# A two-model chain in one kernel: another order for the attention heads of the second model

## The chip, the cores and the metric

The kernel runs on one core of a Trainium2 chip. The metric is the time of one execution on the device, in microseconds (us); lower is better.

## The reference, cut to what matters

A sequence of 512 tokens of width 1024 goes through a first model (a stick-breaking attention layer, an HGRN2 layer and two MLPs) and then through two layers of a second. The diff touches the second model alone. One layer of it:

```python
h = rms_norm(x, norm_g[l]) * (1.0 + scale) + shift
gq, gk, gv, glr, gz, dq, dk, dv, dz = split_columns(h @ w_in[l])
# GLA: 4 heads in 2 pairs; depthwise conv of 4 taps and silu on q, k, v; states over 8 chunks of 64 tokens
o_gla = rms_norm(gla(gq, gk, gv, glr)) * silu(gz)
# differential attention: 4 heads, two maps each, key width 64, value width 128, causal by chunks of 64
q, k = rms_norm(dq), rms_norm(dk)                  # per map
for each block of 128 queries:                     # 4 blocks; block j sees 128 * (j + 1) keys
    p = softmax(mask(q_block @ k.T))               # maps 0 and 1
    attn = p[0] - lam * p[1]
    o = attn @ v
o_diff = rms_norm(o) * (1 - lam_init) * silu(dz)
x = x + gate * (concat(o_gla, o_diff) @ w_out[l])
```

## The kernel before, in words

All activations lie transposed (features on the partitions, 512 tokens along a row). Every weight tile of 1024x128 comes in over the SP queue, is cut by ScalarE into a rounded part `w_hi` (line 205, `split_hi`) and by GpSimd into the rest `w_lo` (line 210, `split_lo`), one tile ahead of its use. A tile's product is 24 matmuls of 128x512 on TensorE (`gemm`, lines 222, 226 and 229), in two halves of 12, into one of two banks `ps_g`. The half `(T, 0)` of a tile may begin when the bank's last user, tile T-2, has been read: `reader(T-2)` names the semaphore and its count. For the q and k tiles of an attention head that is VectorE's normalising product (line 1583), for a v tile ScalarE's copy (line 1496), for a z tile, the gate, VectorE's last SiLU product (`evac3`, line 1538).

A layer has 29 tiles of w_in, numbered 0 to 28 (0 for the gate's rank, 1 to 6 and 7 to 12 for the GLA pairs g0 and g1, then four each for the attention heads d0 to d3: q, k, v, z), and 8 of w_out. Between the halves the other steps are strewn. A planner, `schedule()`, writes one list `STEPS`: for each half-tile the steps that follow it. `OWN` gives the steps that belong to the item whose tiles run, `BACK` those of the item before it, whose back half runs under the next item's tiles. Each of the engines walks the same list (`b2_pe`, `b2_act`, `b2_dve`, `b2_pool`) and issues its part of every step, in this order and with no other choice: what stands earlier in the list and waits holds up all that stands behind it on that engine.

The steps of a head: `evac 0` and `evac 1` square q and k on ScalarE (line 368); `stat q`, `stat k` sum the squares on TensorE (line 1391), take ln and exp on ScalarE (382, 385) and multiply on VectorE (1583). `evac 2` copies v, `turn v` transposes it (1406, 408). `evac 3`, `ln 3`, `evac2 3`, `exp 3`, `evac3 3` make silu(z): VectorE 245, ScalarE 425 and 427, VectorE 431, ScalarE 1485, VectorE 1538. `scores j` is two matmuls, one for each map (1437); on VectorE, for each map, a mask (1628), a maximum (1630) and its sign (1632); on ScalarE the exponential of each map with its row sum (1529); then on VectorE 1637 to 1646, which scale the maps and subtract one from the other. `attn j` transposes the result on TensorE (1445) and VectorE copies it (1652). `pv` multiplies with v (1451), `square o` and `stat o` normalise and gate the output (368, 1391, 382, 385, 1590, 1594), and ScalarE and VectorE split it in `a_hi` (1513) and `a_lo` (`olo`, 1598) for the product with w_out. The steps of a GLA pair are like it (`taps`, `evac*`, `decay`, `turn`, `update`, `read`, `square`, `stat`, `olo`).

Both maps' scores have one bank each, `ps_z[0]` and `ps_z[1]`, whatever the block, so scores j+1 wait for the exponentials of block j; the transposes go to `ps_z[2]`, the turns (v's too) to `ps_t`. After tile 28 the rest of the list runs together with the first two tiles of w_out, which take up the heads' outputs slice by slice (`out`, `DRAIN`). The buffer `bsq_b` for squares and `bls_b` for the SiLU exist once.

Of the kernel before, what the change touches and what calls it, by code (L numbers as in the profile page):

```python
# [8 lines left out]
P = 128  # L9
# [3 lines left out]
ST = SEQ // P  # L13
# [4 lines left out]
NEG = -1e30  # L18
# [90 lines left out]
def build_program(nc, stream, ada_w, x_in, vecs_in, mats_in, lvmask_in, wgk_in, y_out):  # L109
    with ExitStack() as ctx:  # L110
# [1095 lines left out]
        def hg_pool(pool, g, a, b):  # L1206
# [6 lines left out]
            for i, l in enumerate([(2, 3), (4, 5), (6, 7)]):  # L1213
# [3 lines left out]
                if g: split_lo(pool, t + (i + 2))  # L1217
# [7 lines left out]
        OWN = {"gla": {}, "diff": {1: [("evac", 0)], 2: [("stat", "q")], 3: [("evac", 1)], 4: [("stat", "k")],  # L1225
                                   5: [("evac", 2)], 6: [("turn", "v")], 7: [("evac", 3)],
                                   8: [("ln", 3), ("evac2", 3), ("exp", 3)], 9: [("evac3", 3)]}}
        for _c in range(4):
            OWN["gla"].setdefault(2 * _c + 1, []).extend([("taps", _c), ("evac", _c)])
            OWN["gla"].setdefault(2 * _c + 2, []).append(("ln", _c))  # L1230
            OWN["gla"].setdefault(2 * _c + 3, []).append(("evac2", _c))
            OWN["gla"][2 * _c + 4] = [("exp", _c), ("evac3", _c)]
        for _i in (1, 3, 5, 7, 9):
            OWN["gla"][_i].sort(key=lambda s: ("taps", "evac2", "evac").index(s[0]))
        for _c in range(4, 6):
            OWN["gla"].setdefault(2 * _c + 1, []).append(("evac", _c))
            OWN["gla"].setdefault(2 * _c + 2, []).extend([("ln", _c), ("evac2", _c), ("exp", _c)])
            OWN["gla"].setdefault(2 * _c + (3 if _c == 4 else 2), []).insert(0 if _c == 4 else 3, ("evac3", _c))
        BACK = {("gla", "gla"): {0: [("decay",)], 1: [("decay2",)], 2: [("turn", 0)], 4: [("turn", 1)],
                                 6: [("turn", "k")], 8: [("update",)], 10: [("read",), ("square", 0)],  # L1240
                                 11: [("stat", 0), ("square", 1)], 12: [("olo", 0)], 13: [("stat", 1)],
                                 14: [("olo", 1)]},
                ("gla", "diff"): {0: [("decay",)], 1: [("decay2",), ("turn", 0)], 2: [("turn", 1)],
                                  3: [("turn", "k")], 4: [("update",)], 6: [("read",), ("square", 0)],
                                  7: [("stat", 0), ("square", 1)], 8: [("olo", 0)], 9: [("stat", 1)],
                                  10: [("olo", 1)]},
                ("diff", "diff"): {0: [("scores", 0)], 1: [("scores", 1)], 2: [("attn", 0), ("scores", 2)],
                                   4: [("attn", 1), ("scores", 3)], 5: [("attn", 2)], 7: [("attn", 3)],
                                   8: [("pv",), ("square", "o")], 9: [("stat", "o")], 10: [("olo", "o")]}}

        DRAIN = [[(0, 0, 3)], [(1, 0, 3)], [(0, 3, 5)], [(1, 3, 4)], [(1, 4, 5)], [(0, 5, 6)], [],
                 [], [(1, 5, 6), (0, 6, 7)], [(1, 6, 7)]]

        def schedule():
            steps = [("gemm", 0, 0), ("gemm", 0, 1), ("gate_in",)]
            left = {}
            before = None
            for it in ITEMS + [None]:  # L1260
                n = 0 if it is None else (12 if it[0] == "gla" else 8)
                due = [list(left.get(i, [])) for i in range(16)]
                if it:
                    for i in OWN[it[0]]:
                        due[i] += [s + (it,) for s in OWN[it[0]][i]]
                    if it[0] == "gla":
                        due[0].append(("gate", it[1]))
                        due[1].insert(0, ("gate2", it[1]))
                if before:
                    back = BACK[before[0], it[0] if it else "diff"]  # L1270
                    for i in back:
                        due[i] += [s + (before,) for s in back[i]]
# [3 lines left out]
                left = {i - n: due[i] for i in range(n, 16) if due[i]}  # L1276
                if it is None:
                    steps.append(("split",))
                    for i in range(16):
# [3 lines left out]
                before = it  # L1283
            return steps
# [3 lines left out]
        TURNS = [s[1:] for s in STEPS if s[0] == "turn"]  # L1288
# [26 lines left out]
        b_ls, b_turn = LogSig("b_ls", bls_b), Turn("b_turn", ps_t)  # L1315
# [50 lines left out]
        def b2_pe(pe, l):  # L1366
            T = T_B2 + l * B2_TILES
            for s in STEPS:
# [24 lines left out]
                elif s[0] == "turn":  # L1393
                    src = {"k": res[parity(it)][1], 0: res[parity(it)][2], 1: res[parity(it)][3], "v": bvT_b}[s[1]]
                    n = nth(TURNS, s[1:], l)
                    if s[1] == "k":
                        pe.wait_ge(gk_ready, item_n(it, l) + 1)
                    elif s[1] in (0, 1):
                        pe.wait_ge(bres_ready, swish_n(2 + s[1], it, l))
                    else:  # L1400
                        pe.wait_ge(dv_ready, item_n(it, l) + 1)
# [29 lines left out]
                elif s[0] == "scores":  # L1431
                    j, w = s[1], P * (s[1] + 1)
                    pe.wait_ge(bstd_used, nth(STATS, ("k", it), l).v + 1)
                    pe.wait_ge(dexp_ready, (item_n(it, l) * ST + j) * 2)
                    for m in range(2):
                        r = slice(DH * m, DH * m + DH)
                        nc.tensor.matmul(ps_z[m][:, 0:w], res[parity(it)][0][r, P * j:P * j + P],  # L1437
                                         res[parity(it)][1][r, 0:w], start=True, stop=True).then_inc(ds_ready, 1)
                elif s[0] == "attn":
                    j, n = s[1], item_n(it, l) * ST + s[1]  # L1440
                    pe.wait_ge(dattn_ready, n + 1)
                    pe.wait_ge(dat_ready, n)
# [12 lines left out]

        def b2_act(act, l):
            T = T_B2 + l * B2_TILES
            for s in STEPS:
# [27 lines left out]
                elif s[0] == "evac" and it[0] == "diff" and s[1] < 3:  # L1486
# [33 lines left out]
                elif s[0] == "scores":  # L1520
                    j, w = s[1], P * (s[1] + 1)
                    for m in range(2):
                        n = (item_n(it, l) * ST + j) * 2 + m
                        act.wait_ge(dneg_ready, n + 1)
                        if n >= 4:
                            act.wait_ge(dattn_ready, (n - 2) // 2)
                            act.wait_ge(dturned, (n - 2) // 2)
                        k = 2 * j + m
                        act.activation(p_b[j % 2][m][:, 0:w], ps_z[m][:, 0:w], ACT.Exp, bias=sml[:, 24 + k:25 + k],
# [10 lines left out]
        def b2_dve(dve, l):  # L1540
            T = T_B2 + l * B2_TILES
            for s in STEPS:
# [57 lines left out]
                elif s[0] == "turn":  # L1600
                    dst = {"k": ktok_b, 0: vtok_b[0], 1: vtok_b[1], "v": res[parity(it)][2]}[s[1]]
                    b_turn.dve(dve, nth(TURNS, s[1:], l), dst)
# [18 lines left out]
                elif s[0] == "scores":  # L1621
                    j, w = s[1], P * (s[1] + 1)
                    for m in range(2):
                        n = (item_n(it, l) * ST + j) * 2 + m
                        k = 2 * j + m
                        dve.wait_ge(ds_ready, n + 1)

                        nc.vector.memset(ps_z[m][0:CHUNK, w - CHUNK:w], NEG).then_inc(dmask_ready, 1)
                        dve.wait_ge(dmask_ready, n + 1)
                        nc.vector.reduce_max(sml[:, 16 + k:17 + k], ps_z[m][:, 0:w], AX.X).then_inc(dmax_ready, 1)  # L1630
                        dve.wait_ge(dmax_ready, n + 1)
                        nc.vector.tensor_scalar(sml[:, 24 + k:25 + k], sml[:, 16 + k:17 + k], -1.0, None,
                                                ALU.mult).then_inc(dneg_ready, 1)

                    n = item_n(it, l) * ST + j
# [12 lines left out]
                elif s[0] == "attn":  # L1648
# [4 lines left out]
                                          ps_z[2][:, 0:P * (j + 1)].rearrange("p (i q) -> p i q", q=P)  # L1653
# [236 lines left out]
```

## Time and profile before

| | before |
|---|---|
| median of 3 runs | 2031.79 us (2030.16 to 2036.35) |
| the profiled execution, whole | 2029.41 us |
| its span in the profile | 2027.6 us |
| TensorE matmul busy | 1885.9 us (93%) |
| VectorE, ScalarE, GpSimd busy | 1225.2, 862.3, 751.2 us |
| mean granted TensorE clock, of full speed | 0.971 |

The first model takes the first 1400 us of the span. The second model's layer 0 runs from there to about 1710, layer 1 from there to the end. Each ends in six tiles of w_out, in which TensorE never waits.

### The profile page before, as it was taken

How to read it: one execution, taken by the hardware profiler on the slowest of the kernel's cores; microseconds unless marked ns; L12 is line 12 of the kernel's file. 1: busy time of each engine (PE TensorE's matmuls, PEld its weight loads, DVE VectorE, ACT ScalarE, POOL GpSimd, SP SyncE). 2: the span in 40 equal slices, each digit the busy share in tenths (PEclk: the TensorE clock that was granted, in tenths of full speed). 3: DMA queues.
4: the chain of work that ended last, by engine and by line, in shares of the span. 5: the costliest groups of instructions: out<-in, count | busy, mean ns of one | idle time of the engine just before them, and what ended most of it. 6: DMA issues, size and time to landing. Idle time of an engine off the chain costs nothing.

```text
span 2027.6 us, 25617 instructions
## 1 busy us (share of the span) xinstructions
PE 1885.9 (93%) x8662; PEld 1472.5 (73%) x8662; DVE 1225.2 (60%) x1771; ACT 862.3 (43%) x1361; POOL 751.2 (37%) x346
## 2 busy tenths in 40 slices
PE   7999889999999899998899999998999978999988
PEld 5666568887888787777788878886777646676756
DVE  5667658614753678898678217634665656674561
ACT  6666634312433444444443213323554433454441
POOL 3222133444444544554344443443332213332212
PEclk9999999999999999999999999998999998999999
DMA  4111125433533211111145334432221112221212
GB/s 147 63 53 62 42 84 156 146 93 114 166 114 94 83 52 53 63 52 52 42 142 167 96 103 146 146 99 66 84 66 60 54 41 83 73 63 54 72 42 73
DMA packets 49222, 175.27 MB, mean 86 GB/s; under 512 B 5472, under 2 KB 5600, under 8 KB 49136
## 3 DMA queue, kind: packets, MB, share of 16 engines
q1 hardware_dynamic: 42224, 148.98, 23.6%
q10 hardware_dynamic: 6912, 25.17, 4.0%
q8 instruction: 51, 0.84, 0.2%
q14 instruction: 35, 0.29, 0.0%
HBM read 172.03 MB, written 2.10 MB: 86 GB/s over the span
## 4 chain that ended last, share of the span: by engine, by line
PE 36%; DVE 8%; ACT 4%; issue 3%; POOL 1%; ACTq 0%; DVEq 0%; POOLq 0%
PE ps_g L222 11%; PE ps_g L226 10%; PE ps_g L229 10%; DVE scr L1564 1%; DVE scr L431 1%; PE ps_o L1451 1%; PE ps_s L1391 1%; DVE sml L1630 1%; PE ps_zt L1437 1%; DVE scr L293 1%; POOL w_lo L210 0%; ACT scr L425 0%; DVE scr L1590 0%; DVE a_lo L1598 0%; ACT scr L1485 0%
## 5 line engine op out<-in xcount | busy, mean ns | idle before, releaser
L210 POOL TENSOR_TENSOR w_lo<-raw,w_hi 128x1024 fp32r<-128x1024 f32 x274 | 668.5, 2440 | 1210.2 <-ACT w_hi L205 1210.1
L222 PE MATMUL ps_g<-h_hi,w_hi 128*128 128x512 f32 x1424 | 420.2, 424 | 39.7 <-DVE scr L1538 12.1
L205 ACT ACTIVATE w_hi<-raw 128x1024 fp32r<-128x1024 f32 x274 | 288.8, 1054 | 390.3 <-PE ps_g L229 385.0
L226 PE MATMUL ps_g<-h_lo,w_hi 128*128 128x512 f32 x1424 | 381.3, 397 | 0.4 <-DVE h_lo L255 0.4
L229 PE MATMUL ps_g<-h_hi,w_lo 128*128 128x512 f32 x1424 | 374.5, 392 | 0.0
L222 PEld LDWEIGHTS ps_g<-h_hi,w_hi 128*128 128x128 f32 x1424 | 260.3, 194 | 127.0 <-issue 63.9
L226 PEld LDWEIGHTS ps_g<-h_lo,w_hi 128*128 128x128 f32 x1424 | 273.7, 192 | 63.5 <-DVE h_lo L255 1.4
L229 PEld LDWEIGHTS ps_g<-h_hi,w_lo 128*128 128x128 f32 x1424 | 270.2, 190 | 58.4
L222 PE MATMUL ps_g<-a_hi,w_hi 128*128 128x512 f32 x768 | 206.8, 406 | 17.1 <-DVE a_lo L1598 7.5
L226 PE MATMUL ps_g<-a_lo,w_hi 128*128 128x512 f32 x768 | 197.6, 393 | 0.0
L229 PE MATMUL ps_g<-a_hi,w_lo 128*128 128x512 f32 x768 | 197.2, 393 | 0.0
L222 PEld LDWEIGHTS ps_g<-a_hi,w_hi 128*128 128x128 f32 x768 | 145.4, 192 | 58.1 <-issue 24.4
L318 DVE TENSOR_TENSOR scr<-ps_g,scr 128x512 f32<-128x512 f32 x32 | 22.1, 692 | 261.8 <-PE ps_g L229 261.8
L226 PEld LDWEIGHTS ps_g<-a_lo,w_hi 128*128 128x128 f32 x768 | 145.3, 189 | 31.8 <-issue 0.7
L229 PEld LDWEIGHTS ps_g<-a_hi,w_lo 128*128 128x128 f32 x768 | 145.3, 189 | 31.3
L813 ACT ACTIVATE scr<-ps_g 128x512 f32<-128x512 f32 x64 | 38.3, 598 | 213.6 <-PE ps_g L229 183.1
L855 DVE TENSOR_TENSOR scr<-scr 128x512 f32<-128x512 f32 x64 | 100.9, 1576 | 9.4 <-ACT scr L813 7.9
L758 DVE TENSOR_REDUCE scr<-scr 128x128 f32<-128x1024 f32 x48 | 97.2, 2025 | 4.8
L1203 POOL TENSOR_TENSOR scr<-scr 128x512 f32<-128x512 f32 x64 | 79.5, 1257 | 55.4 <-ACT scr L1004 27.6
L753 DVE TENSOR_TENSOR scr<-scr,small 128x1024 f32<-128x1024 f32 x48 | 63.7, 1327 | 41.0 <-DMA scr<-ada_weights 40.9
L920 PEld LDWEIGHTS ps_zt<-scr 128*128 128x128 f32 x512 | 65.4, 193 | 20.4 <-DVE scr L1132 10.7
L920 PE MATMUL ps_zt<-scr 128*128 128x64 f32 (+1 forms) x512 | 65.5, 273 | 12.1 <-DVE scr L1132 12.1
(166 smaller groups left out, 2071.1 us busy)
## 6 DMA issues: line engine op xcount, KB each, us to landing
raw<-weights SPq DMA_DIRECT2D x274, 512.0 KB, 3.5
scr<-ada_weights ACTq DMA_DIRECT2D x48, 512.0 KB, 4.3
x<-x_tiles SPq DMA_DIRECT2D x8, 256.0 KB, 5.3
y<-x SPq DMA_DIRECT2D x8, 256.0 KB, 3.2
lvmask<-level_masks SPq DMA_DIRECT2D x1, 512.0 KB, 8.4
mats<-squares SPq DMA_DIRECT2D x1, 448.0 KB, 6.4
vecs<-vectors SPq DMA_DIRECT2D x1, 95.5 KB, 2.0
wgk<-gate_weights SPq DMA_DIRECT2D x1, 32.0 KB, 8.6
```

Of the source, the lines that this page charges most:

```text
L205: nc.scalar.activation(w_hi[:, t.rep % 2], raw[:, raw_slot(t)], ACT.Copy).then_inc(whi_ready, 1)
L210: nc.gpsimd.tensor_tensor(w_lo[:, t.rep % 2], raw[:, raw_slot(t)], w_hi[:, t.rep % 2].bitcast(F32), ALU.subtract).then_inc(wlo_ready, 1)
L222: nc.tensor.matmul(bank[:], w_hi[:, t.rep % 2, kk], rhs(k)[0], start=(first and n == 0), stop=False)
L226: nc.tensor.matmul(bank[:], w_hi[:, t.rep % 2, kk], rhs(k)[1], start=False, stop=False)
L229: ins = nc.tensor.matmul(bank[:], w_lo[:, t.rep % 2, kk], rhs(k)[0], start=False, stop=(last and n == len(kts) - 1))
L318: nc.vector.tensor_tensor(tmp_x[0], bank, rstd_x, ALU.mult).then_inc(scaled, 1)
L753: nc.vector.tensor_tensor(ada_b[slot], ada_b[slot], csil.unsqueeze(2).to_broadcast([P, KT, P]), ALU.mult).then_inc(ada_mul, 1)
L758: nc.vector.tensor_reduce(ada_sum[:, slot], ada_b[slot].rearrange("p k f -> p f k"), AX.X, ALU.add).then_inc(ada_part, 1)
L813: act.activation(r_b[k % 2], ps_g[k % 2][:], ACT.Relu).then_inc(relu_done, 1)
L855: nc.vector.tensor_tensor(s_b[k % 2], r_b[k % 2], r_b[k % 2], ALU.mult).then_inc(asq_ready, 1)
L920: ins = nc.tensor.matmul(out, k[:, ts], rhs, start=True, stop=True)
L1203: nc.gpsimd.tensor_tensor(blocks(d_b[l % 2], n), b, b[:, :, m:m + 1].to_broadcast([P, SEQ // n, n]), ALU.subtract).then_inc(hd_ready, 1)
```

## The change

Scores of even blocks go to the banks `ps_zt[:, 0:2]`, those of odd blocks to `ps_zt[:, 2:4]`, and the transposed result of a block goes into the first bank of its own pair; so `scores j` waits for the copy of block j-2 in place of the exponentials of block j-1. Mask, maximum and sign are one instruction each for both maps. The VectorE part behind the exponentials is a step of its own, `soft j`. v's turn moves to the bank `ps_o`, with semaphores of its own.

`OWN` and `BACK` become one function, `own_steps`, that places all of an item's steps by half-tiles counted from its own first tile. A head's scores begin at half 6 (8 before), its `pv` at 15 (16 before), `stat o` at 16; pair g1's back half begins at 9 (12 before). Where a half-tile has steps of two items, the earlier item's stand first.

```diff
+        def own_steps(it):
...
+            if it[0] == "diff":
+                put(1, ("evac", 0))
+                put(2, ("stat", "q"))
+                put(3, ("evac", 1))
+                put(4, ("stat", "k"))
+                put(5, ("evac", 2))
+                put(6, ("turn", "v"), ("scores", 0))
+                put(7, ("evac", 3), ("scores", 1), ("soft", 0))
+                put(8, ("attn", 0), ("soft", 1), ("ln", 3), ("evac2", 3), ("exp", 3))
+                put(9, ("scores", 2), ("attn", 1), ("evac3", 3))
+                put(10, ("scores", 3), ("soft", 2))
+                put(11, ("attn", 2), ("soft", 3))
+                put(13, ("attn", 3))
+                put(15, ("pv",), ("square", "o"))
+                put(16, ("stat", "o"))
+                put(17, ("olo", "o"))
+                return own
...
+            if it[1] < GLA_PAIRS - 1:
+                back = {12: [("decay",)], 13: [("decay2",)], 14: [("turn", 0)], 16: [("turn", 1)], 18: [("turn", "k")],
+                        20: [("update",)], 22: [("read",), ("square", 0)], 23: [("stat", 0), ("square", 1)],
+                        24: [("olo", 0)], 25: [("stat", 1)], 26: [("olo", 1)]}
+            else:
+                back = {9: [("decay",)], 10: [("decay2",), ("turn", 0)], 11: [("turn", 1)], 12: [("turn", "k")],
+                        13: [("update",)], 15: [("read",)], 16: [("square", 0)], 17: [("stat", 0), ("square", 1)],
+                        18: [("olo", 0), ("stat", 1)], 19: [("olo", 1)]}
...
-        DRAIN = [[(0, 0, 3)], [(1, 0, 3)], [(0, 3, 5)], [(1, 3, 4)], [(1, 4, 5)], [(0, 5, 6)], [],
-                 [], [(1, 5, 6), (0, 6, 7)], [(1, 6, 7)]]
+        DRAIN = [[(0, 0, 3)], [(1, 0, 2)], [(1, 2, 4)], [(0, 3, 5)], [(0, 5, 6)], [(1, 4, 5)], [], [(1, 5, 6)],
+                 [(0, 6, 7), (1, 6, 7)]]
...
-                due = [list(left.get(i, [])) for i in range(16)]
+                due = [list(left.get(i, [])) for i in range(32)]
                 if it:
-                    for i in OWN[it[0]]:
-                        due[i] += [s + (it,) for s in OWN[it[0]][i]]
+                    own = own_steps(it)
+                    for i in own:
+                        due[i] += [s + (it,) for s in own[i]]
...
                 elif s[0] == "scores":
-                    j, w = s[1], P * (s[1] + 1)
+                    j, w, n = s[1], P * (s[1] + 1), item_n(it, l) * ST + s[1]
                     pe.wait_ge(bstd_used, nth(STATS, ("k", it), l).v + 1)
-                    pe.wait_ge(dexp_ready, (item_n(it, l) * ST + j) * 2)
+                    if n >= 2:
+                        pe.wait_ge(dat_ready, n - 1)
...
-                        ins = nc.tensor.transpose(ps_z[2][:, ts], p_b[j % 2][0][:, ts], mats[:, M_ID])
+                        ins = nc.tensor.transpose(s_bank[j % 2][:, 0, ts], p_b[j % 2][0][:, ts], mats[:, M_ID])
...
+                    pe.wait_ge(v_turn.done, item_n(it, l) + (2 if it[1] < DIFF_HEADS - 1 else 1))
...
+                    z = s_bank[j % 2]
+                    dve.wait_ge(ds_ready, n + 1)
+                    nc.vector.memset(z[0:CHUNK, :, w - CHUNK:w], NEG).then_inc(dmask_ready, 1)
+                    dve.wait_ge(dmask_ready, n + 1)
+                    nc.vector.reduce_max(sml[:, 16 + 2 * j:18 + 2 * j], z[:, :, 0:w], AX.X).then_inc(dmax_ready, 1)
...
+                elif s[0] == "soft":
+                    j, w, n = s[1], P * (s[1] + 1), item_n(it, l) * ST + s[1]
                     dve.wait_ge(dexp_ready, 2 * n + 2)
```

The lists that result for the tiles of head d2, which carry d1's back half, are, before:

```
t21.0: ln 3 d1, evac2 3 d1, exp 3 d1, pv d0, square o d0, scores 0 d1
t21.1: evac3 3 d1, stat o d0, evac 0 d2, scores 1 d1
t22.0: olo o d0, stat q d2, attn 0 d1, scores 2 d1
```

and after:

```
t20.1: pv d0, square o d0, evac 3 d1, scores 1 d1, soft 0 d1
t21.0: stat o d0, attn 0 d1, soft 1 d1, ln 3 d1, evac2 3 d1, exp 3 d1
t21.1: olo o d0, scores 2 d1, attn 1 d1, evac3 3 d1, evac 0 d2
t22.0: scores 3 d1, soft 2 d1, stat q d2
```

## Rows read from the trace of the kernel before

**Rows 1.** Busy time of each engine by stage, layer 0 of the second model

```profile
core 0: us, PE busy (x) PEld busy (x) DVE busy (x) ACT busy (x) POOL busy (x), PEclk, DMA share, GB/s
1562.10:1596.30 34.20, 32.89 (x144) 22.84 (x142) 20.93 (x54) 17.05 (x35) 9.63 (x4) 1.00 0.18 53
1630.40:1672.40 42.00, 29.60 (x123) 19.41 (x122) 22.33 (x62) 15.14 (x33) 4.75 (x2) 0.95 0.11 35
```

**Rows 2.** What TensorE waited for: tiles 11 to 20, then the last stage

```profile
engine line waited for: us in total, times, longest us
PE ps_zt L1437 <- ACT scr L1529: 2.9, 1, 2.9
PE ps_g L222 <- DVE scr L1538: 2.1, 2, 1.6
PE ps_s L1391 <- ACT scr L368: 1.7, 1, 1.7
...
PE ps_g L222 <- DVE a_lo L1598: 3.7, 1, 3.7
PE ps_zt L1445 <- DVE scr L1652: 3.7, 1, 3.7
PE ps_zt L1437 <- ACT scr L1529: 3.3, 2, 2.2
```

**Rows 3.** TensorE's time line in a head: start, us, engine, line

```profile
1573.99 1.20 PE L222 MATMUL ps_g<-h_hi,w_hi 128*128 128x512 f32 x4
1576.84 1.02 PE L1391 MATMUL ps_s<-scr,mats 128*128 128x512 f32 x2
1577.79 0.70 PE L1437 MATMUL ps_zt<-scr 64*128 64x256 f32 x4
...
1582.92 0.27 PE L1445 MATMUL ps_zt<-mats,scr 128*128 128x128 f32 x1
1583.12 0.92 PE L1437 MATMUL ps_zt<-scr 64*128 64x384 f32 x4
1583.97 1.21 PE L222 MATMUL ps_g<-h_hi,w_hi 128*128 128x512 f32 x4
```

**Rows 4.** The same head on VectorE, ScalarE and GpSimd

```profile
1569.36 0.61 ACT L425 ACTIVATE scr<-scr 128x512 f32<-128x512 f32 x1
...
1570.67 0.69 DVE L431 SCALAR_TENSOR_TENSOR scr<-ps_g,scr 128x512 f32<-128x512 f32 x1 [1.05 <-ACT scr L427]
...
1579.28 0.75 DVE L1590 SCALAR_TENSOR_TENSOR scr<-ps_o,small,scr 128x512 f32<-128x512 f32 x1 [1.78 <-ACT scr L385]
...
1580.79 0.63 ACT L1513 ACTIVATE a_hi<-scr 128x512 fp32r<-128x512 f32 x1 [1.54 <-DVE scr L1594]
...
1582.91 0.17 DVE L1637 RECIPROCAL sml<-sml 128x2 f32<-128x2 f32 x1 [0.63 <-ACT scr L1529]
...
1583.90 2.47 POOL L210 TENSOR_TENSOR w_lo<-raw,w_hi 128x1024 fp32r<-128x1024 f32 x1 [11.98 <-ACT w_hi L205]
...
1584.03 2.90 DVE L1598 TENSOR_TENSOR a_lo<-scr,a_hi 128x512 fp32r<-128x512 f32 x1
```

**Rows 5.** One head's instructions by line and shape: busy us, mean ns

```profile
L1630 DVE TENSOR_REDUCE sml<-ps_zt 128x1 f32<-128x512 f32 x3 | 2.1, 692 | 0.1
L1630 DVE TENSOR_REDUCE sml<-ps_zt 128x1 f32<-128x384 f32 x2 | 1.1, 557 | 0.1
L1652 DVE COPY scr<-ps_zt 128x256 f32<-128x256 f32 x1 | 0.4, 415 | 0.0
L1652 DVE COPY scr<-ps_zt 128x512 f32<-128x512 f32 x1 | 0.7, 680 | 0.0
L1538 DVE SCALAR_TENSOR_TENSOR scr<-scr,ps_g 128x512 f32<-128x512 f32 x1 | 0.7, 678 | 0.0
...
L1529 ACT ACTIVATE scr<-ps_zt,sml 128x512 f32<-128x512 f32 x4 | 2.8, 688 | 4.9 <-DVE sml L1632 4.9
```

**Rows 6.** TensorE behind its longer waits: time line, and stretches with granted clock

```profile
1453.65 2.04 PE L222 MATMUL ps_g<-h_hi,w_hi 128*128 128x512 f32 x4 [3.76 <-DVE scr L1538]
...
1453.00:1458.00 5.00, 4.34 (x13) 0.66 0.26 99
1542.00:1547.00 5.00, 3.80 (x10) 0.50 0.23 93
```

More of the change, by code:

```diff
@@ L1222, in build_program @@
         FIRST_TILE = {it: 1 + 6 * it[1] if it[0] == "gla" else 1 + 6 * GLA_PAIRS + 4 * it[1] for it in ITEMS}
[L1225 to L1249, printed above, removed]
@@ L1253, in build_program, with put @@
-        DRAIN = [[(0, 0, 3)], [(1, 0, 3)], [(0, 3, 5)], [(1, 3, 4)], [(1, 4, 5)], [(0, 5, 6)], [],
-                 [], [(1, 5, 6), (0, 6, 7)], [(1, 6, 7)]]
+        def own_steps(it):
+            own = {}
+            def put(half, *steps):
+                own.setdefault(half, []).extend(steps)
+            if it[0] == "diff":
[15 more added lines that the diff above has]
+                return own
+            for c in range(4):
+                put(2 * c + 1, ("taps", c), ("evac", c))
+                put(2 * c + 2, ("ln", c))
+                put(2 * c + 3, ("evac2", c))
+                put(2 * c + 4, ("exp", c), ("evac3", c))
+            for i in (1, 3, 5, 7, 9):
+                own[i].sort(key=lambda s: ("taps", "evac2", "evac").index(s[0]))
+            for c in range(4, 6):
+                put(2 * c + 1, ("evac", c))
+                put(2 * c + 2, ("ln", c), ("evac2", c), ("exp", c))
+                own.setdefault(2 * c + (3 if c == 4 else 2), []).insert(0 if c == 4 else 3, ("evac3", c))
+            if it[1] < GLA_PAIRS - 1:
[6 more added lines that the diff above has]
+                        18: [("olo", 0), ("stat", 1)], 19: [("olo", 1)]}
+            for i in back:
+                put(i, *back[i])
+            return own
@@ L1268, in schedule @@
                         due[1].insert(0, ("gate2", it[1]))
[L1269 to L1272, printed above, removed]
                 for half in range(n):
@@ L1275, in schedule @@
                     steps += due[half]
-                left = {i - n: due[i] for i in range(n, 16) if due[i]}
+                left = {i - n: due[i] for i in range(n, 32) if due[i]}
                 if it is None:
                     steps.append(("split",))
-                    for i in range(16):
+                    for i in range(32):
                         steps += due[i]
@@ L1287, in build_program @@
         STATS = [s[1:] for s in STEPS if s[0] == "stat"]
-        TURNS = [s[1:] for s in STEPS if s[0] == "turn"]
+        TURNS = [s[1:] for s in STEPS if s[0] == "turn" and s[1] != "v"]
+        V_TURNS = [s[1:] for s in STEPS if s[0] == "turn" and s[1] == "v"]
         SWISH = [s[1:] for s in STEPS if s[0] == "evac3"]
@@ L1314, in build_program @@
         p_b = [[scr2[:, 10 + 2 * j + m] for m in range(2)] for j in range(2)]
[L1315 removed]
+        b_ls, b_turn, v_turn = LogSig("b_ls", bls_b), Turn("b_turn", ps_t), Turn("v_turn", ps_o)
+        s_bank = [ps_zt[:, 0:2], ps_zt[:, 2:4]]
         b_unit = Unit("b_unit", M_HEADS, DH, bsq_b, brstd_b)
@@ L1621, in b2_dve @@
                 elif s[0] == "scores":
[L1622 to L1635, printed above, removed]
+                    j, w, n = s[1], P * (s[1] + 1), item_n(it, l) * ST + s[1]
+                    z = s_bank[j % 2]
[3 more added lines that the diff above has]
+                    nc.vector.reduce_max(sml[:, 16 + 2 * j:18 + 2 * j], z[:, :, 0:w], AX.X).then_inc(dmax_ready, 1)
+                    dve.wait_ge(dmax_ready, n + 1)
+                    nc.vector.tensor_scalar(sml[:, 24 + 2 * j:26 + 2 * j], sml[:, 16 + 2 * j:18 + 2 * j], -1.0, None,
+                                            ALU.mult).then_inc(dneg_ready, 1)
+                elif s[0] == "soft":
+                    j, w, n = s[1], P * (s[1] + 1), item_n(it, l) * ST + s[1]
                     dve.wait_ge(dexp_ready, 2 * n + 2)
```

45 lines of the change are left out of this document (24 added, 21 removed).

## The prediction

> **What bounds the kernel now.** Steps are named by the half-tile of matmuls they follow: t21.0 is the first half of tile 21 of a layer of the second model; d0 to d3 are the attention heads, g0 and g1 the GLA pairs. I read three views, for the second model alone, since the diff touches nothing before it. First the busy time by stage [rows 1]: of one head's 34.2 us TensorE works 32.9, with its clock at 1.00, VectorE 20.9 and ScalarE 17.1. TensorE's own queue sets the time there, and no more than 1.3 us a head can be won from it. In the last stage, after the last tile of w_in, TensorE works 29.6 of 42.0: the room is there. Second, what TensorE waited for [rows 2]: from tile 11 to tile 20 one wait of 2.9 for the exponentials of block 0 (line 1437), 2.1 for a SiLU product on VectorE (line 1538), 1.7 for a square on ScalarE; in the last stage 3.7, 3.7 and 3.3. Third, the time lines of a head [rows 3, 4], from which the steps below are priced. Rows 1 to 5 are of layer 0; layer 1 runs the same steps, so each sum is doubled.
>
> **Two bank pairs.** Scores of block j+1 no longer wait for the exponentials of block j; scores j+2 wait for the copy of block j instead. That takes away the 2.9 [rows 2], and with it the slow clock behind it: 0.50 over the next 5 us [rows 6], 2.5 us of full speed. In a steady head there is no such wait to take away (1.3 idle in all). The separate semaphore for v's turns, and its bank ps_o, cost nothing: TensorE reaches pv a half-tile (2.85 us, the distance of two starts in rows 3) after the turn, and the copy between takes about 0.7, as a row of 128x512 does [rows 5].
>
> **Joined softmax steps.** Four heads of four blocks in two layers lose a mask, a reduction and a sign each. The reduction over two maps of 384 lies between one of 384 (0.56) and two (1.11); at the slope from 384 to 512 columns (0.135 for 128) it is 0.96 [rows 5]; for two of 512 it is 1.23. Mask, sign and gaps I take at 0.4 together (nothing to 0.7, one reduction more). So 1.35 for block 2 and 1.6 for block 3. VectorE has 13 us a head to spare, so the saving alone is worth nothing: it counts only where a chain ends on VectorE.
>
> **The new order: what now stands before a tile's bank is free.** TensorE may not begin tile 22 before `evac3` of tile 20 (head d1's gate z) has read the bank (`reader`). Before, t21.1 began with `evac3 3`, ahead of the normalisation of d0's output, and scores 1 of d1 were the only attention step in front. Now that product stands on VectorE behind stat o (d0), the copy of attn 0, soft 1, `evac2`, olo (d0), scores 2 and the copy of attn 1, and two of these need TensorE's work from after t21.1 itself. Count from the end of stat o on TensorE (1577.79 in rows 3). VectorE begins its product 1.49 later, and ScalarE copies a_hi at 3.00 [rows 4]. VectorE: copy of attn 0 (some 0.3) to 3.3, soft 1 to 4.4 (1.12 from the reciprocal's start to the next step, rows 4). ScalarE: a_hi to 3.6, then the two functions of `ln 3`, 1.31 from the first to VectorE's `evac2` [rows 4]: it starts at 4.9, ends at 5.6. Then olo 0.7 to 6.3, scores 2 joined 1.35 to 7.7, copy of attn 1 0.42 to 8.1, `evac3` 0.68 to 8.8 [rows 5], TensorE free to go at 8.9. TensorE itself: attn 0 0.20, t21.1 2.85, scores 2 0.85 [rows 3], attn 1 about 0.3, and some 0.6 of waits for the copy of attn 0 and for soft 1: it is there at 4.8. So t22.0 waits **4.1 us**. The floor, were all else early: after scores 2, 0.15 to hand over, 1.35, 0.42, 0.68, 0.1, less 0.3 for attn 1: **2.4 us**.
>
> Then t23.0, which wants stat q's product on VectorE: behind scores 3 now stand 1.75 of joined steps, two exponentials (1.4, rows 5), stat q on ScalarE and VectorE (1.49 and 0.75): 5.4 us against 4.05 that TensorE has to do (stat q 0.95, a half 2.85, attn 2 0.25). It waits 1.3. Queued behind the waiting tile are all later scores and turns; the weights aren't: w_hi and w_lo are made a tile ahead.
>
> After a wait of 3.76 TensorE came back slow: four matmuls in 2.04 where 1.21 is usual [rows 3, 6], clock 0.66 over 5 us, 1.7 us lost; that is a mean of the two levels, 1.2 and 2.4 GHz. I take 1.5 behind each wait over 3 us, between 0.8 (that first group alone) and 2.5. The Trainium skill says in "TensorE: Matmul & The Clock Gate", HAM oscillation, that a kernel which idles between groups of matmuls is throttled again at every gap and pays half of the throttled time. By that rule the waits at t18.0 and t19.0, too, could cost, some 1 us more a layer; with no loss behind any wait the sum would be 6 us less a layer.
>
> Per head: 0.6 + 4.1 + 1.3 + 1.5 - 1.3 (the idle time of now) = +6.2; it comes at the turns d0 to d1 and d1 to d2 behind it, so twice a layer, **+12**.
>
> **The GLA pairs and d0.** The same order puts stat 0 of g0 before `evac3 4` of g1 on VectorE at t12.1, and t13.0 needs that: 3.00 + 0.68 + 0.1 after stat 0's end, less about 0.35 for turn 1: a wait of 3.4, none now, and 1.5 of clock. At t15.0 `square 0` of g1 stands before stat k of d0 though it writes the buffer that stat k reads; ScalarE waits there, and stat 1 comes some 1.5 late; attn 0 of d0 waits for soft 0 (1.5), t18.0 for `evac3 3` (the floor, 2.4), t19.0 1.3, stat q 0.4. Together 12.0. Away go 2.9, 2.1 and 1.7 [rows 2] and 2.5 of clock: 9.2. **+2.8** (0 to +5).
>
> **The last stage.** The last head starts from the same place (scores 0 and 1 before the split) and loses its first waits, but the product of d3's gate again stands last before output tile 1, 4.1; attn 0 1.2, scores 2 1.9, attn 1 0.3, attn 2 1.8, small ones 0.5, and the last slice, which wants d3's normalised output, 3.0: 12.8 of idle time against 12.4 now (42.0 - 29.6). One turn has gone ahead, and pv no longer runs slow behind a 3.7 wait. **-1** (-2.5 to +0.5).
>
> Sum of a layer: 12 + 2.8 - 1 = 13.8, so 27.6 for both. The profiled execution took 2029.41 around a span of 2027.6: 2057. It lies 2.4 under the median of the runs shown, which I let stand as noise.
>
> **Rivals.**
> (a) Faster: the gate's product is never late. Then the waits of [rows 2] go: 6.7 and 2.5 of clock in front, 3.3 behind, 12.5 a layer: 2007. For it: they are real waits on single banks. Against it: the chain must be 4.1 shorter, and its last 2.4 us cannot begin before scores 2. The Trainium skill speaks for this one: "Perfetto Trace Analysis", Optimizing Tensor Performance, Matmuls, has independent matmul groups rotate through PSUM banks so that the evacuation of one overlaps the next. The trace agrees for d0 alone, where the 2.9 stands.
> (b) No difference: only the floors are met (2.4) and no clock is lost: per head 0.6 + 2.4 + 1.3 - 1.3 = 3.0, with the last stage at -2.5 and the pairs at 0: 3.5 a layer, 2036, at the edge of what the runs tell apart. Against it: the clock did fall after each wait of this size.
> (c) Much slower: VectorE's olo took 2.90 where 0.69 is usual, beginning just after GpSimd's line 210 [rows 4]. If such a meeting falls on each of the four gate chains of a layer, 2.2 x 4 x 2 = 18 more: 2075. Against it: GpSimd's split of the next weights should by my count end before stat o's product begins. The Trainium skill gives the lock in "SBUF — State Buffer", Who interferes with whom: two SBUF inputs on VectorE against a GpSimd op.
> (d) The forecast.
>
> **Numbers.** (d) 0.70, (c) 0.14, (b) 0.09, (a) 0.07. Runs of this kernel tell about 0.3% (6 us) from no change. Faster 0.07, same 0.08, slower 0.85. The likeliest: 2057; its own range, from clock losses of 0 to 2.5 and the bounds above, 2040 to 2070. The range reaches to 2034, half into (b), and to 2072, short of (c).
>
> **What would show it.** Right: TensorE waits on the SiLU product (now line 1538) of 3 to 5 us before tiles 13, 22 and 26 and before output tile 1, and on stat q's product before 19, 23 and 27; the clock under 0.8 behind the long ones; a head from t20.0 to t24.0 of 38 to 41 us instead of 34.2; no wait of scores for exponentials. Wrong: heads that stay near 34, or `evac3` beginning before scores 2 has ended; then the order that I read from the lists isn't what VectorE follows, and the time falls to (a).

## The result, and the profile of the changed kernel

The changed kernel takes 2060.61 us (median of 4 runs, 2060.13 to 2063.05) where the kernel before took 2032.88 beside it: a ratio of 1.0143, 95% interval 1.0127 to 1.0159, so 27.7 us slower. The forecast was 2057. The profiled execution has a span of 2061.2 and a time of 2063.05. That is 33.6 us more than the span of the profile before; the profiled runs lie 2.4 above and 3.5 below their medians, which accounts for the difference to 27.7. One execution of all those below, of the run with the normalisation back in its place, came out 6% longer at a granted clock of 0.84 instead of 0.97; it is left out of that run's figures.

First the busy time by stage in layer 0, with the same tiles at the edges: t12.0 to t20.0, the head to t24.0, and the last stage [rows 1].

```profile
core 0: us, PE busy (x) PEld busy (x) DVE busy (x) ACT busy (x) POOL busy (x), PEclk, DMA share, GB/s
1480.10:1568.90 88.80, 78.72 (x403) 58.56 (x403) 50.46 (x89) 41.57 (x74) 22.98 (x10) 0.94 0.20 60
1568.90:1609.20 40.30, 34.77 (x144) 24.59 (x142) 19.25 (x41) 16.76 (x35) 9.53 (x4) 0.92 0.18 53
1649.70:1691.90 42.20, 31.39 (x119) 19.46 (x118) 18.70 (x43) 13.64 (x30) 4.75 (x2) 0.87 0.08 25
```

A head went from 34.2 to 40.3. VectorE and ScalarE have less to do in it than before; TensorE's own busy time grew, at a clock of 0.92 instead of 1.00. Second, what TensorE waited for over both layers, two lines of the kernel before and then the changed kernel:

```profile
engine line waited for: us in total, times, longest us
PE ps_g L222 <- DVE scr L1538: 12.1, 6, 3.8
PE ps_zt L1437 <- ACT scr L1529: 11.2, 5, 2.9
...
PE ps_g L222 <- DVE scr L1559: 34.3, 10, 3.8
...
PE ps_g L222 <- DVE scr L1604: 7.5, 6, 1.3
PE ps_g L222 <- issue: 7.2, 2, 3.7
PE ps_g L222 <- DVE a_lo L1619: 6.1, 2, 3.0
PE ps_zt L1465 <- DVE scr L1666: 5.5, 6, 1.5
PE ps_zt L1457 <- DVE scr L1672: 5.4, 6, 2.0
```

Line 1559 is the SiLU product (1538 before), 1604 the product of stat q and k. The exponentials (2.9 and 3.3 in [rows 2]) are gone from the list, as the two bank pairs should have it; in the two layers they had been 11.2 us. The product stands first with 34.3, of which 7.5, the wait before tile 7, was there before. The 7.2 put down to `issue` belong to it too: they are the waits before output tile 1, and in layer 0 TensorE begins there at 1671.10, 0.1 after the product of d3's gate has ended on VectorE (1670.32, 0.68 long). Third, the head around tile 22, to be read beside [rows 3, 4]:

```profile
1581.31 1.02 PE L1406 MATMUL ps_s<-scr,mats 128*128 128x512 f32 x2
...
1582.17 0.27 PE L1465 MATMUL ps_zt<-mats,scr 128*128 128x128 f32 x1
...
1585.15 0.28 DVE L1672 COPY scr<-ps_zt 128x128 f32<-128x128 f32 x1
...
1587.11 0.69 DVE L431 SCALAR_TENSOR_TENSOR scr<-ps_g,scr 128x512 f32<-128x512 f32 x1 [0.58 <-ACT scr L427]
1587.71 0.68 DVE L1619 TENSOR_TENSOR a_lo<-scr,a_hi 128x512 fp32r<-128x512 f32 x1
...
1588.61 0.96 DVE L1650 TENSOR_REDUCE sml<-ps_zt 128x2 f32<-128x768 f32 x1
...
1590.02 0.68 DVE L1559 SCALAR_TENSOR_TENSOR scr<-scr,ps_g 128x512 f32<-128x512 f32 x1
...
1590.85 2.04 PE L222 MATMUL ps_g<-h_hi,w_hi 128*128 128x512 f32 x4 [3.82 <-DVE scr L1559]
...
1595.83 1.13 PE L1457 MATMUL ps_zt<-scr 64*128 64x512 f32 x4
...
1602.34 1.17 PE L222 MATMUL ps_g<-h_hi,w_hi 128*128 128x512 f32 x4 [1.25 <-DVE scr L1604]
```

From the end of stat o (attn 0 begins at 1582.17) VectorE reaches the copy of attn 0 after 3.0, `evac2` after 4.9, olo after 5.5, the product after 7.9; TensorE is free after 8.7 and had been there at 4.9. The forecast had 3.0, 4.9, 5.6, 8.1, 8.9 and 4.8. Behind the wait the four matmuls took 2.04 instead of 1.21, and the half 4.98 from start to start instead of 2.85.

Last, the granted clock (the number before the last two of a row): 0.55 behind that wait, and, in the half with the GLA read, 0.83 in layer 0 and 1.00 in layer 1:

```profile
1590.80:1595.80 5.00, 4.95 (x12) 3.67 (x12) 0.00 (x0) 1.67 (x4) 2.36 (x1) 0.55 0.00 0
...
1486.90:1496.00 9.10, 8.05 (x50) 7.12 (x48) 7.28 (x15) 5.77 (x11) 3.06 (x2) 0.83 0.29 64
...
1819.20:1826.90 7.70, 6.62 (x50) 5.74 (x48) 6.11 (x13) 5.13 (x10) 3.07 (x2) 1.00 0.21 68
```

### The profile page after: what moved, and what is told of

Same layout as the page of the kernel before. It is cut to its first block, busy times and chain, and to the rows that moved or that the text cites. A ratio compares the mean times of both kernels' runs of the same rounds, so it can differ in the third digit from the quotient of the medians.

```text
span 2061.2 us, 25457 instructions
## 1 busy us (share of the span) xinstructions
PE 1896.2 (92%) x8662; PEld 1478.6 (72%) x8662; DVE 1218.3 (59%) x1675; ACT 859.1 (42%) x1361; POOL 753.7 (37%) x346
## 4 chain that ended last, share of the span: by engine, by line
PE 36%; DVE 10%; ACT 4%; issue 2%; DVEq 0%; ACTq 0%
PE ps_g L222 11%; PE ps_g L226 10%; PE ps_g L229 10%; DVE scr L1585 2%; DVE scr L431 1%; PE ps_s L1406 1%; DVE sml L1650 1%; PE ps_o L1472 1%; PE ps_zt L1457 1%; ACT scr L382 1%; ACT scr L385 1%; DVE scr L1611 1%; ACT scr L425 1%; DVE scr L1559 1%; DVE scr L293 0%
## 5 line engine op out<-in xcount | busy, mean ns | idle before, releaser
L222 PE MATMUL ps_g<-h_hi,w_hi 128*128 128x512 f32 x1424 | 426.1, 428 | 68.1 <-DVE scr L1559 34.3
L1203 POOL TENSOR_TENSOR scr<-scr 128x512 f32<-128x512 f32 x64 | 79.5, 1256 | 55.4 <-ACT scr L1004 27.6
```

What stands on the lines that cost most here:

```text
L222: nc.tensor.matmul(bank[:], w_hi[:, t.rep % 2, kk], rhs(k)[0], start=(first and n == 0), stop=False)
L1203: nc.gpsimd.tensor_tensor(blocks(d_b[l % 2], n), b, b[:, :, m:m + 1].to_broadcast([P, SEQ // n, n]), ALU.subtract).then_inc(hd_ready, 1)
```

## Experiments

Each ratio is to the kernel before on the same chip, with its 95% interval. Edits are to the changed kernel, and waits and heads are those of layer 0 in the profiled execution, unless another is named.

**The product ahead of scores 2.**

```diff
-                put(9, ("scores", 2), ("attn", 1), ("evac3", 3))
+                put(9, ("evac3", 3), ("scores", 2), ("attn", 1))
```

> The changed kernel with one list altered: at a head's half 9 the gate's product (evac3 3) stands before scores 2 and attn 1, not behind them; stat o of the head before still comes first. Theory, the product's place behind scores 2: 1.35 and 0.42 us leave the chain, so the waits before tiles 22 and 26 fall from 3.8 to 2.0, that before tile 18 (2.6) goes, and the one before output tile 1 (3.6) halves; 12 us a layer with the clock, 2036, or 2045 if the clock still falls. Rival, the normalisation of the head before (stat o) is what makes the product late and the place behind scores 2 only follows it: nothing to win, 2055 to 2061.

Measured: 2049.96, ratio 1.0099 (1.0077 to 1.0121), between what the theory and its rival gave. The head from t20.0 to t24.0 takes 38.0. The wait before tile 22 is shorter (2.30; the theory had 2.0), and the clock falls behind it all the same:

```profile
1584.73 2.05 PE L222 MATMUL ps_g<-h_hi,w_hi 128*128 128x512 f32 x4 [2.30 <-DVE scr L1559]
```

So the place of the product on VectorE sets the wait. That the normalisation, which still stands in front, keeps the other 2.3 is shown by two runs further down: 0.60 with the normalisation behind the product, 2.30 with it in front.

**The SiLU steps first in each half-tile.**

```diff
+                for d in due:
+                    d.sort(key=lambda s: not (s[0] in ("ln", "evac2", "exp", "evac3") and s[-1][0] == "diff"))
```

> The changed kernel with the whole SiLU of a head's gate (ln, evac2, exp, evac3) put first in its half-tiles, as it stood before the change. Theory: the first SiLU product (evac2) then makes VectorE wait for ScalarE's two functions with attn 0, soft 1 and stat o queued behind it, so a wait of some 2.5 us moves to scores 2 (copy of attn 0) and tile 22 waits only 0.4: 4 to 8 us a layer won, 2045 to 2052. Rival, the place of the product is all there is to it: heads of 34 us again, 2025 to 2032.

Measured: 2047.13, ratio 1.0083 (1.0066 to 1.01), heads of 37.6. As forecast, the wait only changed its place: scores 2 now wait for the copy of attn 0 (2.19 in d1 and d2, 4.30 in the last stage), which on VectorE stands behind `evac2`, the first of the SiLU's products, and behind the normalisation. What the product of the gate still holds up, 14.4 in the second line, is nearly all before tiles 7 and 13 (3.7 and 3.2 in each layer), not in the heads.

```profile
PE ps_zt L1459 <- DVE scr L1674: 17.8, 8, 4.3
PE ps_g L222 <- DVE scr L1561: 14.4, 6, 3.7
```

**The normalisation of the head before, last in its half-tile.**

```diff
+                for d in due:
+                    d.sort(key=lambda s: s[:2] in (("stat", "o"), ("olo", "o")))
```

> The changed kernel with stat o and olo put last in their half-tiles, behind the head's own steps; the gate's product stays behind scores 2 and attn 1. Theory: only the floor is left, a wait of 2.4 us before tiles 18, 22 and 26 and output tile 1: 5 to 8 us a layer, 2044 to 2051. Rival, stat o alone was the cause: the waits before tiles 22 and 26 go, 2035 or less.

Measured: 2064.28, ratio 1.0163 (1.0139 to 1.0188). The theory missed: no gain. Soft 1, moved forward, now begins while GpSimd splits weights (line 210), and its scaling step takes 2.20 where 0.34 is usual. Nor does the normalisation get out of the way: last in its own half-tile, stat o still stands ahead of scores 2, which belong to the next, and VectorE waits 1.93 for it (line 1613). Tile 22 waits 4.93.

```profile
1581.76 2.39 POOL L210 TENSOR_TENSOR w_lo<-raw,w_hi 128x1024 fp32r<-128x1024 f32 x1 [9.03 <-ACT w_hi L205]
...
1582.10 2.20 DVE L1665 TENSOR_SCALAR scr<-scr,sml 128x256 f32<-128x256 f32 x1
...
1587.36 0.75 DVE L1613 SCALAR_TENSOR_TENSOR scr<-ps_o,small,scr 128x512 f32<-128x512 f32 x1 [1.93 <-ACT scr L385]
...
1591.29 2.05 PE L222 MATMUL ps_g<-h_hi,w_hi 128*128 128x512 f32 x4 [4.93 <-DVE scr L1561]
```

**Product half a tile sooner, and the normalisation last.**

```diff
-                put(8, ("attn", 0), ("soft", 1), ("ln", 3), ("evac2", 3), ("exp", 3))
-                put(9, ("scores", 2), ("attn", 1), ("evac3", 3))
+                put(8, ("attn", 0), ("soft", 1), ("ln", 3), ("evac2", 3), ("exp", 3), ("evac3", 3))
+                put(9, ("scores", 2), ("attn", 1))
+                for d in due:
+                    d.sort(key=lambda s: s[:2] in (("stat", "o"), ("olo", "o")))
```

> The changed kernel with the gate's product at half 8, behind attn 0 and soft 1, and stat o and olo last in their half-tiles. Theory: product ready some 2 us before TensorE wants tile 22, no wait on it in any head nor in the last stage; heads of 34 to 35 us instead of 40.3; 17 us a layer: 2025 to 2031. Rival, TensorE's time is lost to the slower clock and to contention of the denser VectorE work rather than to these waits: 2045 or more.

Measured: 2042.87, ratio 1.0071 (1.0049 to 1.0094). The wait before tile 22 fell to 0.60, but the head still takes 38.6: 0.76 before scores 3, 0.87 before attn 2 and 1.75 before tile 23 came in its place. The size was missed by about 15 us; the time lies nearer the rival's 2045.

```profile
1579.03 1.16 PE L222 MATMUL ps_g<-h_hi,w_hi 128*128 128x512 f32 x4 [0.60 <-DVE scr L1561]
...
1591.14 1.65 PE L222 MATMUL ps_g<-h_hi,w_hi 128*128 128x512 f32 x4 [1.75 <-DVE scr L1606]
```

**The same, with the GLA pair's product first at t12.1.** One line more:

```diff
+                    d.sort(key=lambda s: s != ("evac3", 4, ("gla", 1)))
```

> The run with the gate's product half a tile sooner (2043), with the product of tile 12 of the second GLA pair also set ahead of the statistics of the first pair in its half-tile. Theory (the wait of 3.2 before tile 13 and the slow clock behind it are a term of their own, 3.2 + 1.5, twice): 7 to 10 us less than that run, 2033 to 2036. Rival (that wait hides the read's and the first head's waits, which then take its place): 2039 to 2043.

Measured: 2042.65, ratio 1.0062 (1.005 to 1.0074): in the rival's range. The wait of 3.2 before tile 13 is gone, yet t12.0 to t20.0 went from 86.9 only to 84.9. Part of that is the clock at the GLA read: behind it four matmuls took 2.06 in this profile and 1.18 in that of the previous experiment. In the heads two groups of small VectorE steps grew in both runs, here in this one (busy us, mean ns):

```profile
L1656 DVE TENSOR_SCALAR sml<-sml 128x2 f32<-128x2 f32 x32 | 14.1, 441 | 1.1
...
L1667 DVE TENSOR_SCALAR scr<-scr,sml 128x256 f32<-128x256 f32 x8 | 10.2, 1274 | 0.0
```

In the changed kernel their means are 169 and 344.

**The same, with the normalisation back in its place.** The sort on stat o and olo is taken out again.

> The run with the products of the gate half a tile sooner in heads and GLA pair (2043), with stat o and olo back in their places of the change, ahead of scores 2 instead of behind. Theory (what is left of the loss in that run are VectorE's steps of soft 1 and scores 3 that meet GpSimd's split, 2.2 instead of 0.34 and 2.0 instead of 0.17; with the normalisation in place they start at other times and miss it): heads of 36 to 37.5 us, 2032 to 2038. Rival 1 (they meet it anyway, or others do): 2041 to 2047. Rival 2 (the product then waits for the normalisation): 2047 or more.

Measured: 2042.86 (median of five executions), ratio 1.0063 (1.004 to 1.0085): no gain. The two means are back at 209 and 344, so the steps do miss the split, but the product waits for the normalisation again, and the clock falls; the head takes 38.1. The time is in rival 1's range, the mechanism is rival 2's.

```profile
1583.00 2.04 PE L222 MATMUL ps_g<-h_hi,w_hi 128*128 128x512 f32 x4 [2.30 <-DVE scr L1561]
```

**TensorE kept busy in the waits before tiles 22 and 26.** The results of the extra matmuls go nowhere.

```diff
+                    if j == 1 and it[1] in (1, 2):
+                        pe.wait_ge(b_unit.ln_done, nth(STATS, ("o", ("diff", it[1] - 1)), l).v + 1)
+                        for _ in range(14):
+                            nc.tensor.matmul(ps_s[:], h_hi[:, 0, 0:P], h_hi[:, 1], start=True, stop=True)
```

> The changed kernel with 14 matmuls of 128x128 more behind the copy-bound step attn 1 of heads d1 and d2, into a bank that nothing reads then; they start when the normalisation of the head before is done, so they lie inside the wait of 3.8 us before tiles 22 and 26, and their results go nowhere. Theory (the clock lost behind that wait is a term of the sum): the half after it takes 2.9 instead of 4.98, four times in the program, so 5 to 8 us less: 2052 to 2056. Rival (the slow half is not due to the idle time, or is hidden in the next wait): 2059 to 2062, and the half after stays at 5.

Measured: 2051.65, ratio 1.011 (1.0095 to 1.0124), below the changed kernel's interval. The half behind the wait takes 2.91 from start to start:

```profile
1580.42 3.45 PE L1470 MATMUL ps_s<-h_hi 128*128 128x512 f32 x14
1584.50 1.16 PE L222 MATMUL ps_g<-h_hi,w_hi 128*128 128x512 f32 x4 [0.62 <-DVE scr L1563]
```

The ratios differ by 0.0033, 6.7 us, 1.7 for each of the four waits; the two intervals leave some 4 us of doubt on the 6.7. In the trace the half is shorter by 2.07. The extra work lay inside the wait, since tile 22 begins 5.3 after scores 2 with it as without, and the clock did not fall behind it.

**Heads at the old half-tiles, with the two bank pairs and joined steps.**

```diff
-                put(6, ("turn", "v"), ("scores", 0))
-                put(7, ("evac", 3), ("scores", 1), ("soft", 0))
...
+                put(8, ("ln", 3), ("evac2", 3), ("exp", 3), ("scores", 0), ("soft", 0))
+                put(9, ("evac3", 3), ("scores", 1), ("soft", 1))
+                put(10, ("attn", 0), ("scores", 2), ("soft", 2))
+                put(12, ("attn", 1), ("scores", 3), ("soft", 3))
```

(attn 2 at 13, attn 3 at 15, pv at 16, stat o at 17, olo at 18; SiLU steps first.)

> The changed kernel, with its two bank pairs, joined steps and v's own turn, but with the steps of the heads' back halves at the half-tiles where they stood before, and the SiLU steps first in each half-tile; the GLA pairs keep the new order. Theory (the new times are what costs, the banks and joined steps cost nothing): heads go back to 34 to 34.5 us and no wait on the product before tiles 22 and 26; what is left is the GLA pair's +6 a layer less the gains on the first head's banks: 2035 to 2043. Rival (the two bank pairs or the joined reduction themselves hold something up, as a joined reduction of two banks must wait for both scores): heads of 36 or more, 2046 to 2056.

Measured: 2063.27, ratio 1.0163 (1.015 to 1.0176). The theory fell: going back to the old half-tiles won nothing. At the old ones scores 2 and 3 of every head wait for the copy of attn 0 and 1:

```profile
PE ps_zt L1460 <- DVE scr L1675: 29.9, 16, 4.9
```

```profile
1579.94 0.27 PE L1468 MATMUL ps_zt<-mats,scr 128*128 128x128 f32 x1
...
1581.62 0.17 DVE L1660 RECIPROCAL sml<-sml 128x2 f32<-128x2 f32 x1 [1.09 <-ACT scr L1552]
...
1582.73 0.68 DVE L1622 TENSOR_TENSOR a_lo<-scr,a_hi 128x512 fp32r<-128x512 f32 x1
...
1583.33 0.28 DVE L1675 COPY scr<-ps_zt 128x128 f32<-128x128 f32 x1
...
1583.76 0.96 PE L1460 MATMUL ps_zt<-scr 64*128 64x384 f32 x4 [3.55 <-DVE scr L1675]
```

In the kernel before, transposes had a bank of their own, and scores j+1 waited for an exponential. Now a block's transposes go into its scores' bank, and the pair comes free only with the copy, a whole chain later. In this run the copy itself is late: TensorE had done the transpose at 1579.94, but on VectorE soft 1, which waits 1.09 for exponentials, and olo stand in front. The old half-tiles with the copy ahead of soft 1 were not run, nor was the new order on the old banks; so the run shows that with these banks the old half-tiles cost as much, not that the new ones cost nothing. The Trainium skill's rule in "Perfetto Trace Analysis", Optimizing Tensor Performance, Matmuls, to rotate independent groups through banks, was rival (a)'s; here the second pair was had by taking the bank in which the transposes stood, and no run with it came below the kernel before.

**Joined steps alone, on the kernel before:** one mask, reduction and sign for both maps, one bank pair, the old lists.

```diff
+                    z = ps_zt[:, 0:2]
+                    nc.vector.memset(z[0:CHUNK, :, w - CHUNK:w], NEG).then_inc(dmask_ready, 1)
...
+                    nc.vector.reduce_max(sml[:, 16 + 2 * j:18 + 2 * j], z[:, :, 0:w], AX.X).then_inc(dmax_ready, 1)
```

> The kernel before, with the mask, reduction and sign of the two maps joined and nothing else changed: one bank pair, the old lists. Theory (VectorE has 13 us to spare in a head, so the instructions saved are worth nothing): 2029 to 2036, no difference. Rival 1 (chains end on VectorE at stat q's product and the last stage): 4 to 10 us faster, 2022 to 2028. Rival 2 (with one bank pair the joined step makes the first map's exponential wait for both scores, and so the next scores): 2038 to 2046.

Measured: 2032.21, ratio 1.001 (0.9996 to 1.0025): worth nothing, cost nothing.

**The kernel before, kept busy in its own waits.**

```diff
+        def keep_busy(n, bank):
+            for _ in range(n):
+                nc.tensor.matmul(bank[:], h_hi[:, 0, 0:P], h_hi[:, 1], start=True, stop=True)
...
+                    if tile == 7 and not half:
+                        keep_busy(14, ps_s)
...
+                    if (it[1], j) in N_BUSY:          # {(0, 1): 10, (3, 2): 7}
+                        pe.wait_ge(b_turn.done, nth(TURNS, ("v", it), l).v + 1)
+                        keep_busy(N_BUSY[it[1], j], ps_t)
...
+                    if (it[1], j) == (3, 3):
+                        keep_busy(14, ps_t)
...
                 b2_pe(pe, l)
+                keep_busy(14, ps_t)
```

> The kernel before, with matmuls of 128x128 by 512 more, into a bank that nobody reads then, inside five of its own waits in each layer: 14 before tile 7, 10 before scores 1 of d0, 7 before scores 2 of d3, 14 before attn 3 of d3, 14 before the last slices of the output. Their results go nowhere. Theory (a wait of 2 to 4 us costs its slow clock as well, about 2 us behind each long one): in the trace of the kernel before some 1.4, 2.5, 1.5 and 3.2 us lie behind these waits in layer 0 and as much or less in layer 1, so 10 to 17 us less: 2013 to 2021. Rival 1 (that holds in the changed kernel's heads alone; elsewhere the next wait takes it up): 2026 to 2031. Rival 2 (the matmuls outlast the waits and delay the scores): 2032 to 2040.

Measured: 2019.69, ratio 0.9936 (0.9918 to 0.9954): faster than both kernels, by 13 us against the one before. Against [rows 6], where the clock was 0.66 and 0.50:

```profile
1453.30:1458.30 5.00, 4.97 (x18) 3.33 (x19) 2.04 (x4) 2.70 (x5) 3.40 (x2) 1.00 0.33 94
1544.10:1549.10 5.00, 3.94 (x17) 2.85 (x18) 4.26 (x13) 3.16 (x8) 0.00 (x0) 1.00 0.14 56
```

It isn't all gain: in this profile the half behind the GLA read took 5.9 from start to start instead of 3.3, in both layers.

**One of these waits alone:** only the 10 matmuls before scores 1 of d0.

> The kernel before, with 10 extra matmuls in the wait for the exponentials of block 0 of d0 alone. Theory: the tile half behind that wait, 4.9 us in layer 0 and 4.4 in layer 1, goes to 2.9 but a wait of 0.4 to 0.9 for the SiLU product stands between: 3 to 5 us less in all, 2025 to 2028. Rival (the product's own wait there grows by as much as the clock gives back): 2029 to 2032.

Measured: 2028.51, ratio 0.9983 (0.997 to 0.9995): 3.5 us less by the ratio, within the theory's 3 to 5, though the interval reaches from 1 to 6 and the median lies between the two ranges. The twelve executions lie from 2024.05 to 2033.12, further apart than the difference, so this run leans to the theory more than it shows it.

**Joined steps and the five busy waits together.**

> The run with only the softmax steps of two maps joined (2032), with the same extra matmuls in the same waits. Theory (joined steps are worth nothing by themselves; the slow clock is the price): the same as the other run of these matmuls within 4 us, 2013 to 2023. Rival (joined steps and busy waits add up, as shorter chains now end sooner): 5 us or more below the other run.

Measured: 2020.82, ratio 0.9952 (0.9935 to 0.9968), the same as without the joined steps within both intervals.

## Why the prediction was right, step by step

- **Two bank pairs:** the waits for exponentials went, as said. That the pair is held until the copy cost more than was weighed: the price of the waits it brings was found in the new order (scores 2, 1.9 forecast and 2.0 measured in the last stage), but not that the order depends on it. By the run at the old half-tiles, the loss of 1.4% can't be put down to the new half-tiles alone; going back to the old ones for the heads does not lower it. The GLA pair's old half-tiles couldn't be tried alone: scores 1 of d0 now need the bank that g1's read holds.
- **Joined steps:** counted at nothing off a chain; the run with them alone gives 1.001. Reductions over two maps were forecast at 0.96 and 1.23 and took 957 and 1224 ns:

```profile
L1663 DVE TENSOR_SCALAR scr<-scr,sml 128x512 f32<-128x512 f32 x8 | 17.2, 2148 | 0.0
L1619 DVE TENSOR_TENSOR a_lo<-scr,a_hi 128x512 fp32r<-128x512 f32 x16 | 14.2, 890 | 2.8 <-ACT a_hi L1534 2.8
L1650 DVE TENSOR_REDUCE sml<-ps_zt 128x2 f32<-128x1024 f32 x8 | 9.8, 1224 | 0.3
L1650 DVE TENSOR_REDUCE sml<-ps_zt 128x2 f32<-128x768 f32 x8 | 7.7, 957 | 0.3
```

- **The new order, per head:** +6.2 forecast; +6.1 and +6.4 in layer 0, +6.4 and +6.5 in layer 1. Its terms: t22.0 3.82 (4.1), t23.0 1.25 (1.3), small waits 0.36 (0.6), clock 2.1 from the half that grew from 2.85 to 4.98 (1.5). The clock term was the one too small; the run that keeps TensorE busy there shows that it is real and apart from the wait itself.
- **GLA pairs and d0:** +2.8 forecast, +6.3 in layer 0 and +3.4 in layer 1. The larger waits came as listed (t13.0 3.20 for 3.4, t18.0 2.56 for 2.4, t19.0 1.25 for 1.3); attn 0 of d0 waited 0.58 and not 1.5, and stat q not at all. What layer 0 has over layer 1 is a slow clock behind a wait of 1.05 at the read, that I had not counted: its half took 9.1 there and 7.7 in layer 1, the next 9.2 and 7.5.

```profile
1505.22 1.15 PE L222 MATMUL ps_g<-h_hi,w_hi 128*128 128x512 f32 x4 [3.20 <-DVE scr L1559]
...
1552.67 1.16 PE L222 MATMUL ps_g<-h_hi,w_hi 128*128 128x512 f32 x4 [2.56 <-DVE scr L1559]
...
1562.09 1.17 PE L222 MATMUL ps_g<-h_hi,w_hi 128*128 128x512 f32 x4 [1.25 <-DVE scr L1604]
```

- **Last stage:** -1 forecast, +0.2 and -2.1. In layer 0 TensorE stood idle for 10.8 and not 12.8, but the sum had put the clock behind the wait before output tile 1 at nothing. It was 0.50 over the next 5 us (0.72 in layer 1), and TensorE's work took 31.4 where it had taken 29.6.
- **The sum:** with +1.3 ahead of t12.0 in layer 0, where the clock over 5 us behind the wait before tile 7 was 0.50 in this profile and 0.70 in the one before, and -0.8 before that, 19.3 and 14.3 against 13.8 twice; by medians 27.7 against 27.6. In the heads the mechanism is right term by term. That the totals agree to 0.1 is luck: the profiled pair, from which these terms are read, lies 33.6 apart.
- **Slips in the sums:** with no loss behind any wait a layer would be 4.5 less by the terms listed (three of 1.5), not 6, and the 2.5 of clock counted as a gain would go too. Rival (a)'s 2007 starts from the median before, the forecast's 2057 from the profiled execution; from the same start (a) is 2004. Neither touches the forecast.
- **The rivals:** (a) and (b) fell with the waits of [rows 2] replaced by longer ones. Of (c) the mechanism came, though not where I put it: the heads' a_lo no longer meet the split (890 ns in the mean over all, [rows 4] show 2.90 for one), but soft 3's scaling does in d0, d1 and d2 of both layers, 2.70 us each (2148 ns in the mean with d3's, 477 in the kernel before), 13.4 us of VectorE in all. No wait of TensorE for attn 3 shows in the trace, so it cost nothing there. In the runs that reorder VectorE the same meeting falls on soft 1 and on the sign, which lie on chains. How much of those runs' time is due to it alone was not separated: the run without the meetings had the normalisation in front instead.

No reordering of VectorE's queue came nearer than 0.6% to the kernel before: each shift of the product, the normalisation, scores 2 or soft 1 moved the wait to another step.

## What to carry to other kernels

When a buffer is doubled by sharing it with a later step, count until when the shared one is held: a second pair of banks that comes free only at the end of the chain can bring waits at either order, as it did here. On an in-order queue, price a reordering by the instruction that stands last before the waited-for one, counting from an event whose time you have; here that gave a 3.8 us wait to 0.3. And where TensorE waits 2 to 4 us for something that can't be shortened, a run of matmuls without a reader inside that wait is worth trying before any reordering: it made the kernel before 0.64% faster.

## What the runs showed of the hardware that was not expected

- A wait's length alone doesn't tell whether the clock falls. Behind 2.56 us at t18.0 it stayed (four matmuls in 1.16), behind 2.30 in the run with the product ahead of scores 2 it fell (2.05). At the GLA read, itself a run of matmuls of 64x64, much the same wait (1.05 and 1.08) was followed by 0.83 over the half in layer 0 and 1.00 in layer 1; in the kernel before kept busy it fell there behind 0.64, behind which it had stayed in the kernel before. So the forecast's word against (b), that the clock fell after each wait of this size, was too much: behind 2.16 before scores 2 of d3, in layer 0 of the kernel before, it stayed at 1.00. The waits of 2.9 us and more in the second model of both kernels were all followed by a slow stretch, 0.50 to 0.72 over the next 5 us. The Trainium skill's "TensorE: Matmul & The Clock Gate", HAM oscillation, tells of waits for a DMA of some 3 to 5 us with a throttled stretch behind each; the waits of that length agree here. The forecast had carried that to t18.0 and t19.0 as well, behind which the clock stayed at 1.00.
- VectorE steps with a single input tile are held by GpSimd's split as well: 2.20 instead of 0.34 for 128x256, and 2.03 instead of 0.17 for the sign of two columns. The second, from the run with the product half a tile sooner:

```profile
1585.06 2.40 POOL L210 TENSOR_TENSOR w_lo<-raw,w_hi 128x1024 fp32r<-128x1024 f32 x1 [8.84 <-ACT w_hi L205]
1585.45 2.03 DVE L1654 TENSOR_SCALAR sml<-sml 128x2 f32<-128x2 f32 x1
```

The Trainium skill's "SBUF — State Buffer", Who interferes with whom, lets `tensor_scalar` take the port pair that VectorE shares with GpSimd in its 2-port modes; these rows agree, in that VectorE's step ends with GpSimd's instruction (1587.48 and 1587.46), but in which mode VectorE ran no row shows. Rival (c) had looked at instructions with two SBUF inputs alone.
